# Constant matmuls on TensorE ahead of 21 of its waits, in a two-block transformer kernel

## What was changed

A new function `keep(n)` lets TensorE multiply the identity by itself n times, 128 columns in float32, into a bank that it knows to be free, or else into the oldest one, after that one's wait. Nothing reads the product. It is called in 21 places of TensorE's program, just ahead of a wait, with n from 3 to 17. The wait for `GB` moves into the loop, where it is met once as before.

```diff
+    def keep(self, n):
+        free = [b for b, f in self.banks if f is None or self.e is None or self.seen.get(self.table[f][0], 0) >= self.table[f][1]]
+        b, freed = (free[0], None) if free else self.banks[0]
+        if freed is not None:
+            self.wait_ge(*freed)
+        for _ in range(n):
+            self.mm(b[:, 0:128], self.ident, self.ident, True, True)
...
-            def pair(inT, tag, W, j, out, key):
+            def pair(inT, tag, W, j, out, key, n=0):
...
                 for q in range(2):
+                    if q:
+                        pe.keep(n)
...
                 for n, g in RES:
+                    if between and (n, g) == (0, 1):
+                        pe.keep(9)
                     if between and (n, g) == (1, 0):
                         between()
+                        pe.keep(4)
...
+            pe.keep(6)
             to_T("x2", tbs(hB), 8, x_in("h1", 1))
...
+            pe.keep(7)
             for tb in range(2):
                 for hp in range(2):
                     b = pe.bank("pxT", (tb, hp))
...
+            pe.keep(4)
             to_T("x4", tbs(hB), 8, x_in("h3", 1))
...
+            pe.keep(5)
             negated_rows("rw2")
...
-            column_pair("w_rwkv_0", 6, 0)
+            column_pair("w_rwkv_0", 6, 0, 7)
...
+            pe.keep(5)
             for j in range(2):
                 b = pe.bank("nrm", j)
...
             for k in range(8):
+                if k == 3:
+                    pe.keep(13)
                 wh, wl, i = weight("w_mla", k)
...
+            pe.keep(4)
             run(products(0))
+            pe.keep(17)
             to_T("c", tbs(cn), 5, x_in("cn", 1))
...
+                pe.keep(13)
                 to_T("ya", tbs(yA), 4, lambda tb: pe.wait_ge("ya", tb))
...
-            pe.wait_ge("GB")
+            KEEP = {(1, 0, 0): 3, (1, 1, 0): 4, (1, 1, 1): 5, (2, 0, 0): 11, (2, 0, 1): 4, (4, 1, 1): 3, (5, 0, 0): 5, (5, 1, 1): 3}
             for l in range(1, 6):
                 for j in range(2):
+                    pe.keep(KEEP.get((l, 0, j), 0))
+                    pe.wait_ge("GB")
...
                 for j in range(2):
+                    pe.keep(KEEP.get((l, 1, j), 0))
                     pe.wait_ge("QX", (l, j, 1))
...
             turns.end("k")
+            pe.keep(4)
             for b_ in range(2):
                 b = pe.bank("MV", b_)
...
+            pe.keep(10)
             for c in range(128):
                 apply(c)
```

More of the change, by code:

```diff
@@ L817, in tensor, with column_pair @@
                     pe.give("dn", (tb, g), "h3", (tb, g))
+            pe.keep(4)
             to_T("x4", tbs(hB), 8, x_in("h3", 1))
-            def column_pair(nm, j, f):
-                pair(xT, "x4", nm, j, "col", f)
+            def column_pair(nm, j, f, n=0):
+                pair(xT, "x4", nm, j, "col", f, n)
                 pe.give("col", f, "col", f)
```

## The program it belongs to

```python
def first_block(x, mem, ...):
    u = rms_norm(h, g_mix[l]) @ w_in[l]
    ...
    h = h + y @ w_out[l]
    h = h + cross_attention(rms_norm(h, g_cross[l]), rms_norm(mem, g_mem[l]), w_xq[l], w_xkv[l], w_xo[l])
    a = jnp.square(jax.nn.relu(rms_norm(h, g_mlp[l]) @ w_up[l]))
    h = h + a @ w_down[l]
    return rms_norm(h, g_final)

def rwkv7_step(state, inp):
    r_t, w_t, k_t, v_t, kk_t, a_t = inp
    sk = jnp.einsum('bhij,bhj->bhi', state, kk_t)
    state = state * w_t[:, :, None, :] - sk[..., None] * (kk_t * a_t)[:, :, None, :] + v_t[..., None] * k_t[:, :, None, :]
    y = jnp.einsum('bhij,bhj->bhi', state, r_t)
    return state, y

def second_block(x, positions, ...):
    p = rms_norm_2(x, g_mix[l]) @ w_in[l]
    y_a = mla_group(p[..., :MLA_COLS], ...)
    y_b = rwkv7_group(p[..., MLA_COLS:], ...)
    x = x + jnp.concatenate([y_a, y_b], axis=-1) @ w_o[l]
    x = x + peer_ffn(rms_norm_2(x, g_ffn[l]), w_pq[l], sub_keys[l], expert_u[l], expert_v[l])
```

## Where the time went without the edit

| | |
|---|---|
| time, median of 3 | 1556.55 us |
| profiled execution: time, span | 1556.33 us, 1554.2 us |
| mean granted TensorE clock | 0.970 |
| TensorE matmuls (PE) busy | 1474.1 us (95%) |
| VectorE (DVE), ScalarE (ACT), GpSimd (POOL) busy | 1044.2, 723.6, 258.8 us |
| chain that ended last | PE 84%, DVE 10%, ACT 3% |

### One profiled run, no edit

One profiled execution on the slowest core, in us unless ns is written; L12 is line 12 of the kernel. 1 busy time (PEld: TensorE's weight loads), 2 busy tenths in 40 slices (PEclk: granted clock), 3 DMA queues, 4 the chain that ended last, 5 costly groups with the idle time before them and its releaser, 6 DMA issues.

```text
span 1554.2 us, 24881 instructions
## 1 busy us (share of the span) xinstructions
PE 1474.1 (95%) x10282; PEld 1320.0 (85%) x10282; DVE 1044.2 (67%) x1829; ACT 723.6 (47%) x1193; POOL 258.8 (17%) x129
## 2 busy tenths in 40 slices
PE   7999899999989779889999999999999999999998
PEld 6887687998877667778999999999998888888886
DVE  5665555664468888463599789999964555555554
ACT  4574454554344434314444454444444444444443
POOL 0046000000045420236798000000000000000000
PEclk9999999999999888869999999999999999999999
DMA  7624433556543400014566654444454666666663
GB/s 272 215 84 135 148 123 109 179 188 193 189 150 107 129 28 2 20 63 136 167 191 188 188 154 146 150 150 144 144 175 155 188 189 189 189 189 189 189 189 122
DMA packets 64879, 235.25 MB, mean 151 GB/s; under 512 B 7424, under 2 KB 7680, under 8 KB 64512
## 3 DMA queue, kind: packets, MB, share of 16 engines
q1 hardware_dynamic: 63904, 231.60, 47.8%
q10 hardware_dynamic: 864, 2.08, 0.4%
HBM read 232.60 MB, written 1.05 MB: 150 GB/s over the span
## 4 chain that ended last, share of the span: by engine, by line
PE 84%; DVE 10%; ACT 3%; issue 1%; DMA 1%; POOL 1%; ACTq 0%; DVEq 0%
PE ps L130 83%; PE ps L139 1%; ACT spl L142 1%; DVE spl L145 1%; DVE pm L145 1%; DMA raw<-in_w_in_a 1%; DVE prep L145 1%; DVE be L145 1%; DVE pm L154 1%; ACT QK L142 1%; DVE hx L145 1%; DVE pR L145 1%; DMA par<-in_par 1%; DVE junk L145 1%; DVE zs L145 0%
## 5 line engine op out<-in xcount | busy, mean ns | idle before, releaser
L130 PE MATMUL ps<-xhl,spl 128*128 128x256 f32 x4944 | 607.2, 283 | 5.1 <-POOL spl L145 3.2
L142 ACT ACTIVATE spl<-raw 128x1024 fp32r<-128x1024 f32 (+1 forms) x435 | 454.3, 1048 | 314.6 <-PE ps L130 296.5
L130 PEld LDWEIGHTS ps<-xhl,spl 128*128 128x128 f32 x4944 | 592.2, 189 | 8.1 <-POOL spl L145 4.0
L145 DVE TENSOR_TENSOR spl<-raw,spl 128x1024 fp32r<-128x1024 f32 (+1 forms) x343 | 417.5, 1223 | 235.6 <-ACT spl L142 234.0
L130 PE MATMUL ps<-spl,Wr 128*128 128x512 f32 x1536 | 359.7, 397 | 3.3 <-DVE Wr L145 3.3
L130 PEld LDWEIGHTS ps<-spl,Wr 128*128 128x128 f32 x1536 | 291.3, 190 | 71.5 <-DVE Wr L145 3.5
L145 POOL TENSOR_TENSOR spl<-raw,spl 128x1024 fp32r<-128x1024 f32 (+1 forms) x92 | 226.8, 2480 | 284.3 <-ACT spl L142 283.7
L142 ACT ACTIVATE Wr<-GE 128x256 fp32r<-128x256 f32 x128 | 53.3, 417 | 184.5 <-PE ps L130 184.5
L142 ACT ACTIVATE GE<-ps 128x256 f32<-128x256 f32 (+42 forms) x176 | 56.9, 326 | 126.6 <-DVE GE L145 109.9
L145 DVE TENSOR_TENSOR Wr<-GE,Wr 128x256 fp32r<-128x256 f32 x128 | 54.4, 426 | 82.3 <-ACT Wr L142 82.3
L130 PE MATMUL ps<-spl,ahl 128*128 128x512 f32 x384 | 90.1, 397 | 0.0
(11 more groups left out here) (338 smaller groups left out, 1194.2 us busy)
## 6 DMA issues: line engine op xcount, KB each, us to landing
raw<-in_eu SPq DMA_DIRECT2D x128, 512.0 KB, 3.6
raw<-in_ev SPq DMA_DIRECT2D x128, 512.0 KB, 4.2
raw<-in_w_up SPq DMA_DIRECT2D x32, 512.0 KB, 3.6
raw<-in_w_down SPq DMA_DIRECT2D x32, 512.0 KB, 4.3
raw<-in_w_in_a SPq DMA_DIRECT2D x16, 512.0 KB, 5.8
raw<-in_w_pq SPq DMA_DIRECT2D x16, 512.0 KB, 3.6
raw<-in_w_rwkv SPq DMA_DIRECT2D x14, 512.0 KB, 3.9
raw<-in_w_in_t SPq DMA_DIRECT2D x8, 512.0 KB, 3.5
```

The source lines that it names most:

```text
L130: return Done(self, self.e and self.e.matmul(out, l, r, start=st, stop=sp))
L142: return Done(self, self.e and self.e.activation(out, a, f, bias=bias, scale=scale, accum_out=acc))
L145: return Done(self, self.e and self.e.tensor_tensor(out, a, b, op))
```

## Forecast, written ahead of the run

TensorE was taken to bound most of the kernel, losing to waits and the lower clock after them. Savings of 6.6, 4, 3, 2.5 and 4 us gave 20, less some 4: 16, so 1540 us, range 1532 to 1551.

## Measured

About level: a run takes 0.31% less time than it did.

The changed kernel takes 1550.8 us (median of 7 runs, 1550.18 to 1554.66), against 1556.55 us for the kernel before in the same seven rounds. The ratio is 0.9969, with a 95% interval of 0.9958 to 0.9980. It is faster, as forecast, but by 5.75 us (0.31%) and not by 16; the time lies just inside the end of the forecast range, 1551.

A forecast was written before the change was run, and what follows sets the result against it.

The forecast's parts named there:

- The fillers nearly fit the waits that they stand in.: Ahead of the attention output's transposes, 13 constants take some 3.3 us against a 3.15 us wait; overruns cost a few tenths.
- The price of a constant, 0.26 us, and 0.5 at the lower clock.: One 128-column float32 matmul costs about 0.26 us, from eight in 2.05 us; at half speed 0.5 us each.
- The steps of the recurrence, a piece of 13.20 us on the chain with the clock at 0.50, save 6.6.: This whole piece of the chain, at 1.2 GHz before, would save 6.6 us by running at full clock.
- leaves room: In the 13.20 us piece VectorE was busy 2.42 of 6 us, so it would not limit the 6.6 us saving.
- A microsecond gained on TensorE in these steps counts in full for the kernel.: Not stated outright: the 13.20 us piece's saving of 6.6 us entered the kernel's total gain undiminished.
- The doubling levels of the recurrence's inverse, 4 of a possible 6.7, and the short stretches before them.: The 13.49 us piece saves 4, as VectorE is busy 4.85 of 6 us; stretches around 480, 550, 580 save 4 together.
- The first `apply`, 3 us.: The first `apply` matmuls, 1188 to 1194 us, run at clock 0.50 before, would save about 3 us.
- The output projection's piece of 8.47 us, 2.5.: This piece of the chain, in part at the low clock, would save about 2.5 us.
- Some 4 us off for overruns and falling clocks.: Over the whole kernel, some 4 us deducted from 20 for fillers overrunning waits and clocks that fall all the same.

## Afterwards

### Why the prediction was wrong

The main cause of the outcome: constants that fill a wait of TensorE hold its clock at the upper level (2.4 GHz) for the matmuls behind it, and four stages that contain such places became 8.2 us shorter in the profile; 17 constants that stood behind a wait instead of in it took 3.3 us of it back. The kernel took 1550.8 us against 1556.55, a gain of 5.75 us where 16 was forecast. Put alone into the kernel before, the 17 made it slower, 1561.09 us against 1556.88 (ratio 1.0028, 1.0018 to 1.0039). With all constants but these the kernel took 0.9950 of the time before, with all of them 0.9969; these two intervals overlap, but the stage itself took 57.76 us without them and 61.13 with them. The largest forecast gain, 6.6 us in the steps of the recurrence, came to 1.5, because the faster TensorE met a new wait in which the clock fell again.

Point by point:

- *The fillers nearly fit the waits that they stand in.* This step failed in one place. I priced each filler by its length against the wait, and did not ask where it is allowed to write. Ahead of the transposes of the latent input all eight PSUM banks hold products that VectorE reads one after the other. The constants began at 540.78 us after 4.69 us of idle time, released by VectorE's read of the first product, and took 6.07 us; the transposes, which needed the same bank, came at 546.69. The transposes ran at full clock for it, 1.25 us instead of 2.40, which returned only a part. The code says it: where no bank is known to be free, `keep` waits for the oldest.
- *The price of a constant, 0.26 us, and 0.5 at the lower clock.* Near, read from another matmul of 128 columns: 13 constants took 3.17 us with the clock at 1.00, 0.24 each, and 17 took 6.07 us, 0.36 each, with the clock at 0.58 in 540 to 546 us. The Trainium skill, in "FP8 and Floating Point Precision", section "TensorE Precision Notes", says that a true float32 product is four passes through the array; 128 columns four times at 2.4 GHz would be 0.21 us, an estimate from that page. The trace's 0.24 is near it and above it.
- *The steps of the recurrence, a piece of 13.20 us on the chain with the clock at 0.50, save 6.6.* This step failed, and is the largest term that was wrong: the stage gained 1.50 us. The constants held the clock through the wait before it. But TensorE then ran ahead to a wait of 1.58 us for VectorE's new state, the clock fell to 0.50 (1.2 GHz) at 657.7 and stayed there until 678.1, while TensorE was busy nearly throughout. I had seen that VectorE "leaves room", as a share of its time, 2.42 of 6 us. It was not free at the moment that counted: in its program the low parts of the transposed attention output come before the state, and it stood idle for 3.03 us until ScalarE delivered for them, worked 1.66 us on them, and only then turned to the state. With six more constants at that wait the clock was 1.00 from 654 to 678, and the piece took 9.38 us on the chain, 7.78 without the 1.60 of the added constants. So even a held clock saves 3.8 us there: full clock takes 5.4 off these small matmuls and not 6.6, and the filled wait for VectorE costs 1.6.
- *A microsecond gained on TensorE in these steps counts in full for the kernel.* Only in part. With those six constants TensorE came to the output projection 8.80 us sooner after the transposes of the attention output than in the kernel before (15.42 and 24.22), but to its second weight pair only 4.56 sooner (29.57 and 34.13). In between it stood 6.29 us for GpSimd, which had to work through the normalisation of the recurrence's output first. That normalisation starts where the piece of the recurrence's steps ends, takes some 19 us on VectorE and GpSimd up to the split weight (665.39 to 684.40), and waits for little of TensorE.
- *The doubling levels of the recurrence's inverse, 4 of a possible 6.7, and the short stretches before them.* Right in kind and sized too high: from the latent products to the attention output 2.91 us were gained. VectorE was the limit, as forecast: a reduction of 2.28 us for the attention stood ahead of a masked product, which ended at 619.08 us; TensorE's next matmul began at 619.18, after a hole of 1.95 us in the chain for which the profile names no releaser.
- *The first `apply`, 3 us.* Right: 2.44 us, with the clock at 1.00 in 1188 to 1194.
- *The output projection's piece of 8.47 us, 2.5.* The piece itself fell by 2.6 us, to 5.84. The stage gained 1.34: TensorE's speed brought the next split of GpSimd forward to 688.44 us, just ahead of VectorE's last step of the normalisation, which then took 2.75 us instead of 0.69, and TensorE waited for that step. Nor is the 1.34 clearly the fillers': with the 17 alone, and so no constant near this stage, it took 24.83 us, against 25.88 in the kernel before and 24.54 in the change.
- *Some 4 us off for overruns and falling clocks.* The size of the deduction was near (3.33 for the one stage that lost), by luck: its place was not named, and the clock that fell again in the recurrence's steps cost 3.06 us beside it (32.63 and 29.57 with the clock held).

That the clock brings the gain is shown for two stages, 3.94 of the 8.2 us: with one constant in each of the 22 places the clock fell again, the stage with the recurrence's steps was back at 34.15 us (34.13 before, 32.63 in the change) and the `apply` stage at 367.14 (365.44 and 363.00; why it is longer than before stays open). For the doubling levels it is not: there one constant kept 1.80 of 2.91 us, with the clock back earlier in that profile, and how much of that repeats was not tried. For the stage behind the second weight pair it is not either: one constant kept all of it, 24.53 us.

### What to carry to other kernels

A filler needs a place to write, and that place has its own wait: before one is put ahead of a wait, ask what frees the bank it takes, and leave it out where that is the event being waited for. Price a held clock along the chain, not along the engine: a stretch at half speed is worth its lost half only up to the point where another engine's work takes the chain over, and a faster engine meets new waits in which the clock can fall again. Shares of busy time say nothing on whether another engine is free at the moment when it is needed.

### What the runs showed of the hardware that I had not expected

**The clock stayed low through 20 us of matmuls.** In the change TensorE was busy 6.00 of 6 us in 660 to 666, in 666 to 672 and in 672 to 678, and the clock stayed at 0.50, from 657.7 to 678.1. The same matmuls ran at 1.00 throughout when six constants kept it from falling. Elsewhere it was back sooner: in the kernel before it was 0.50 in 1188 to 1194 us and 0.98 in the six us after.

**VectorE can wait for GpSimd inside an instruction.** The same kind of operation on 128 x 512 elements took VectorE 0.69 us or, while GpSimd split a weight, up to 2.84. In the changed kernel, first VectorE's and then GpSimd's timeline:

```profile
681.72 2.84 DVE L155 TENSOR_TENSOR junk<-junk,yst 128x512 f32<-128x512 f32 x1 [1.75 <-POOL yst L155]
...
688.14 0.69 DVE L155 TENSOR_TENSOR junk<-junk,pm 128x512 f32<-128x512 f32 x1
688.87 2.75 DVE L155 TENSOR_TENSOR prep<-junk,rows 128x512 f32<-128x512 f32 x1
```

```profile
681.65 5.18 POOL L155 TENSOR_TENSOR spl<-raw,spl 128x1024 fp32r<-128x1024 f32 x2
688.44 2.63 POOL L155 TENSOR_TENSOR spl<-raw,spl 128x1024 fp32r<-128x1024 f32 x1 [1.61 <-ACT spl L152]
```

Both long ones began just after a split of GpSimd, by 0.07 and 0.43 us, and ended 0.3 to 0.6 us after it: the first after the first half of 5.18, the second after the 2.63. The Trainium skill, in "SBUF — State Buffer", section "SBUF: two separate sides", says that the two engines share a pair of ports, and that for a VectorE operation with two inputs in SBUF, as here, whichever starts first holds the pair for its whole instruction; the trace agrees.

**Profiles differ ahead of the change.** Up to the second projection of the recurrence the profiles lie between 489.48 and 493.31 us, without order by kernel; the granted clock of 156 to 195 us was 1.00 in one and 0.91 in another, with the same constants in both. So a difference of 2 us between two single profiles says little, and the stages above were cut behind that point.
